# Moving token choice and a modulation group to neighbouring stages, and ordering the first down-weight loads behind the gathers

**Trace summary.** One profiled execution on the slowest core, in us unless ns is written; L12 is line 12 of the kernel. 1 busy time (PEld: TensorE's weight loads), 2 busy tenths in 40 slices (PEclk: granted clock), 3 DMA queues, 4 the chain that ended last, 5 costly groups with the idle time before them and its releaser, 6 DMA issues. The chain is left out here.

```text
span 3771.7 us, 58702 instructions
## 1 busy us (share of the span) xinstructions
PE 3478.3 (92%) x23311; PEld 2979.6 (79%) x23311; DVE 1406.6 (37%) x2339; ACT 1177.4 (31%) x1927; POOL 1107.8 (29%) x758
## 2 busy tenths in 40 slices
PE   5989999996999999996999899897998599999995
PEld 3578888873999999996999888665554599999995
DVE  2246656545111111113444355587443411111112
ACT  3134444421222222223222211564221122222222
POOL 0100000000455555542001111786000255555552
PEclk8999999997999999998999999998998799999998
DMA  8020000137888888884223466655441588888885
GB/s 316 21 66 10 11 10 7 35 118 305 290 288 290 288 290 289 290 287 135 84 82 104 145 233 227 244 182 205 151 162 73 199 290 289 289 289 289 289 289 186
DMA packets 333251, 720.96 MB, mean 191 GB/s; under 512 B 24525, under 2 KB 82338, under 8 KB 314978
## 3 DMA queue, kind: packets, MB, share of 16 engines
q1 hardware_dynamic: 306112, 641.61, 47.1%
q0 software_dynamic: 25504, 73.15, 6.6%
q10 hardware_dynamic: 1538, 4.85, 0.3%
HBM read 621.63 MB, written 97.94 MB: 191 GB/s over the span
## 5 line engine op out<-in xcount | busy, mean ns | idle before, releaser
L1662 POOL TENSOR_TENSOR moe_wd_lo<-moe_wd,moe_wd_hi 128x2048 fp32r<-128x2048 f32 x128 | 575.6, 4527 | 23.7 <-ACT moe_wd_hi L1763 22.9
L1721 PE MATMUL banks<-moe_xT,mix_wg 128*128 128x144 f32 x4096 | 522.1, 287 | 3.4 <-DVE moe_xT L1800 1.8
L1721 PEld LDWEIGHTS banks<-moe_xT,mix_wg 128*128 128x128 f32 x4096 | 514.6, 191 | 6.8 <-issue 4.1
L1721 PE MATMUL banks<-moe_xT,mix_wu 128*128 128x144 f32 x4096 | 517.5, 286 | 0.0
L1721 PEld LDWEIGHTS banks<-moe_xT,mix_wu 128*128 128x128 f32 x4096 | 508.2, 190 | 0.0
L1825 DVE TENSOR_TENSOR moe_hid_p<-moe_sg,banks 128x96 f32<-128x96 f32 (+1 forms) x96 | 23.3, 243 | 934.8 <-ACT moe_sg L1779 934.8
L1763 ACT CAST moe_wd_hi<-moe_wd 128x2048 fp32r<-128x2048 f32 x128 | 236.6, 1897 | 36.6 <-DMA moe_wd<-in_moe_w_down 36.2
L99 PE MATMUL banks<-h_hi,conv_w_hi 128*128 128x384 f32 x576 | 195.1, 339 | 11.9 <-DVE conv_w_lo L2042 11.9
L99 PE MATMUL banks<-moe_wd_hi,moe_hid_hi 128*128 128x512 f32 x512 | 205.8, 402 | 0.0
L101 PE MATMUL banks<-moe_wd_hi,moe_hid_lo 128*128 128x512 f32 x512 | 202.5, 395 | 0.0
L100 PE MATMUL banks<-moe_wd_lo,moe_hid_hi 128*128 128x512 f32 x512 | 202.5, 395 | 0.0
(11 more groups left out here) (492 smaller groups left out, 7112.9 us busy)
## 6 DMA issues: line engine op xcount, KB each, us to landing
mix_wg<-in_moe_w_gate SPq DMA_DIRECT2D x64, 2048.0 KB, 8.0
mix_wu<-in_moe_w_up SPq DMA_DIRECT2D x64, 2048.0 KB, 13.1
moe_wd<-in_moe_w_down SPq DMA_DIRECT2D x64, 2048.0 KB, 18.5
d_hin<-ssmz_h SPq DMA_DIRECT2D x18, 1024.0 KB, 6.3
ssd_hin<-d_hin SPq DMA_DIRECT2D x18, 1024.0 KB, 8.0
ssd_x<-d_xs SPq DMA_DIRECT2D x17, 1024.0 KB, 10.0
topk_m_w<-in_w_mod SPq DMA_DIRECT2D x16, 1024.0 KB, 7.9
room<-d_xs SPq DMA_DIRECT2D x16, 1024.0 KB, 5.7
```

Of the source, the lines that this page charges most:

```text
L1662: pool.tensor_tensor(wd_lo[:, half, ks], wd[:, half, ks], wd_hi[:, half, ks].bitcast(F32), ALU.subtract).then_inc(dlo_ok, 1)
L1721: last = pe.matmul(PS[:, bank, CAP * (f - a):CAP * (f - a + 1)], w[:, f // 4, k, P * (f % 4):P * (f % 4) + P], xT[:, k, :], start=(k == 0) ...
```

**Old kernel.**

| | before |
|---|---|
| median of 3 runs | 3777.27 us (3777.0 to 3778.39) |
| the profiled execution | 3773.32 us, span 3771.7 us |
| mean granted TensorE clock | 0.961 of full speed |
| TensorE matmul (PE) busy | 3478.3 us, 92% |
| VectorE (DVE) busy | 1406.6 us, 37% |
| ScalarE (ACT) busy | 1177.4 us, 31% |
| GpSimd (POOL) busy | 1107.8 us, 29% |
| moved from and to memory | 720.96 MB, mean 191 GB/s |

**Task.**

```python
def modulation(cond, w_mod, b_mod):
    m = jax.nn.silu(cond) @ w_mod + b_mod
    return jnp.split(m, N_MOD, axis=-1)          # shift1, scale1, gate1, shift2, scale2, gate2

def mla_project(h, w_dq, q_norm_g, w_uq, w_dkv, kv_norm_g):
    q = (rms_norm(h @ w_dq, q_norm_g) @ w_uq).reshape(...)
    kv = h @ w_dkv
    ckv = rms_norm(kv[..., :KV_LORA], kv_norm_g)
...
def expert_choice_moe(h, w_router, w_gate, w_up, w_down):
    t = h.reshape(bsz * l, d)
    cap = CAPACITY_FACTOR * (bsz * l) // N_EXPERTS        # 128 sample tokens, 16 prompt tokens
    aff = jax.nn.softmax((t @ w_router).astype(jnp.float32), axis=-1)
    gates, idx = lax.top_k(aff.T, cap)
    xe = t[idx]
    hid = jax.nn.silu(jnp.einsum('ecd,edf->ecf', xe, w_gate)) * jnp.einsum('ecd,edf->ecf', xe, w_up)
    ye = jnp.einsum('ecf,efd->ecd', hid, w_down) * gates[..., None].astype(h.dtype)
    out = jnp.zeros_like(t).at[idx.reshape(-1)].add(ye.reshape(-1, d))
...
for l in range(DEPTH):
    sh1p, sc1p, g1p, sh2p, sc2p, g2p = modulation(c_ctx, w_mod[l], b_mod[l])
    ...
    xs = xs + g1s * os_
    xs = xs + g2s * expert_choice_moe(rms_norm(xs, norm2_g[l]) * (1.0 + sc2s) + sh2s, *moe)
```

**Patch.**

1. The start stage computes modulation group 0 only (before: groups 0 and 1). The projection stage computes groups 1 and 2 (before: 2). Group 1's eight accumulating steps go on TensorE at the end of the three token tiles (3, 3 and 2 steps), group 2's behind them, after group 1's row has been copied and turned. The two sums of squares of a tile share one bank. TensorE's loop over the tiles is unrolled.
2. In layer 1 the choice of the sample tokens moves from the choice stage into the output stage. Block 0 (the prompt) comes last there, so the sample probabilities are complete while the last block's products run. Their layout by expert stands amid those products; the sixteen rounds stand on VectorE around the last residual, norm and prompt probabilities (4, 4 and 8 rounds). Values and positions are carried over in `g.aff`. The choice stage of layer 1 keeps the two prompt rounds. Layer 0 is as before.
3. In the expert stage of both layers the first expert's down weights are asked for only when both of the first gathers have landed.

```diff
         turned, ev_a, ev_d = st.sem("turned"), st.sem("ev_a"), st.sem("ev_d")
-        mod = Modulation(st, g, io, 0, [0, 1], room=[room[:, i] for i in range(2)])
+        mod = Modulation(st, g, io, 0, [0], room=[room[:, i] for i in range(2)])
         PS = g.PS
...
                                            bias=g.shift[:, 0, 0, k, bass.ds(3 * i + u, 1)]).then_inc(ev_a, 1)
-                mod.scalar(act, 1)
...
-                for i, k0, k1 in ((1, 0, 3), (2, 3, 6)):
-                    mod.tensor(pe, 1, k0, k1)
+                for i in (1, 2):
                     for u in range(3):
                         turn_block(i, u)
-                mod.tensor(pe, 1, 6, KD)
-                mod.turn(pe, 1)
...
                         evacuate(i, u)
-                mod.vector(dve, 1)
...
         hi_ok, lo_ok = st.sem("hi_ok"), st.sem("lo_ok")
-        mod = Modulation(st, g, io, 0, [2], room=[m.wo_whole[:, i] for i in range(2)])
+        mod = Modulation(st, g, io, 0, [1, 2], room=[m.wo_whole[:, i] for i in range(2)])
         PS = g.PS
...
                 pe.wait_ge(cache_ok, 2)
-                with pe.Fori(0, NT) as i:
+                for i in range(NT):
                     def project(n):
...
                         pe.wait_ge(sq, NM * i + n1)
+                        if i + j:
+                            pe.wait_ge(rt, 2 * i + j)
                         for n in range(n0, n1):
-                            last = pe.matmul(PS[:, 6 + j, 0:TILE], g.ones[:], sqr[:, n, :], start=(n == n0), stop=(n == n1 - 1))
+                            last = pe.matmul(PS[:, 6, 0:TILE], g.ones[:], sqr[:, n, :], start=(n == n0), stop=(n == n1 - 1))
                         last.then_inc(sums, 1)
...
                     sum_up(1, KQ, NM)
+                    mod.tensor(pe, 0, 3 * i, min(3 * i + 3, KD))
                     pe.wait_ge(kc_ok, i + 1)
...
                 pe.wait_ge(rt, 2 * NT)
-                mod.tensor(pe, 0)
+                mod.turn(pe, 0)
+                mod.tensor(pe, 1)
                 pe.wait_ge(lat_ok, NM * NT + NM)
...
                 pe.transpose(PS[:, 0, P * KKV:P * KKV + ROPE], k2[0:ROPE, 0:P], g.ident[0:ROPE, 0:ROPE]).then_inc(tp, 1)
-                mod.turn(pe, 0)
+                mod.turn(pe, 1)
...
                         act.wait_ge(sums, 2 * i + j + 1)
-                        act.activation(root[:, j, :], PS[:, 6 + j, 0:TILE], ACT.Sqrt, scale=1.0 / width,
+                        act.activation(root[:, j, :], PS[:, 6, 0:TILE], ACT.Sqrt, scale=1.0 / width,
                                        bias=epsc[:]).then_inc(rt, 1)
...
                 mod.scalar(act, 0)
+                mod.scalar(act, 1)
...
                     latents(1, KQ, NM)
+                mod.vector(dve, 0)
                 dve.wait_ge(tp, 2)
                 dve.tensor_copy(outs[:], PS[:, 0, 0:KVR + ROPE]).then_inc(out_ok, 1)
-                mod.vector(dve, 0)
+                mod.vector(dve, 1)
...
+    def part_probabilities(self, dve, part, b0, b1):
+        c, steps = slice(b0, b1), Steps(dve, self.chain, before=3 * part)
+        over = [P, b1 - b0, NE]
+        steps.alone(dve.tensor_reduce(self.mx[:, c], self.logits[:, c], X, ALU.max))
+        dve.tensor_tensor(self.less[:, c], self.logits[:, c], self.mx[:, c].unsqueeze(2).to_broadcast(over),
+                          ALU.subtract).then_inc(self.less_ok, 1)
+        dve.wait_ge(self.ex_ok, part + 1)
+        steps.alone(dve.tensor_reduce(self.tot[:, c], self.ex[:, c], X, ALU.add))
+        steps.alone(dve.reciprocal(self.inv[:, c], self.tot[:, c]))
+        dve.wait_ge(self.clear, 3)
+        dve.tensor_tensor(self.pr[:, c, 0:NE], self.ex[:, c], self.inv[:, c].unsqueeze(2).to_broadcast(over),
+                          ALU.mult).then_inc(self.pr_ok, 1)
+
+    def part_exponentials(self, act, part, b0, b1):
+        act.wait_ge(self.less_ok, part + 1)
+        act.activation(self.ex[:, b0:b1], self.less[:, b0:b1], ACT.Exp).then_inc(self.ex_ok, 1)
+
+    def sample_by_expert(self, pe, banks):
+        pe.wait_ge(self.pr_ok, 1)
+        for b in range(1, NB):
+            half, c = (b - 1) // 4, P * ((b - 1) % 4)
+            last = pe.matmul(self.g.PS[32 * half:32 * half + 32, banks[half], c:c + P], self.pr[:, b], self.g.ident[:], start=True, stop=True)
+            if b in (4, 8):
+                last.then_inc(self.pr_mm, 1)
+
+    def prompt_by_expert(self, pe, bank):
+        pe.wait_ge(self.pr_ok, 2)
+        pe.transpose(self.g.PS[0:32, bank, 0:P], self.pr[:, 0], self.g.ident[:]).then_inc(self.pr_mm, 1)
+
     def exponentials(self, act):
...
+def choice_round(dve, chain, done, values, best, found):
+    dve.max(best, values).then_inc(chain, 1)
+    wait_alone(dve, chain, done + 1)
+    dve.max_index(found, best, values).then_inc(chain, 1)
+    wait_alone(dve, chain, done + 2)
+    dve.match_replace(values, best, values, -1.0).then_inc(chain, 1)
+    dve.wait_ge(chain, done + 3)
+
+
 def choose(nc, g, io, layer, mw):
...
                 def rounds(values, lanes, first, count, before):
-                    steps = Steps(dve, chain, before=before)
                     for i in range(count):
                         best, found = (t[0:lanes, first + 8 * i:first + 8 * i + 8] for t in (vals, at))
-                        steps.did(dve.max(best, values))
-                        wait_alone(dve, chain, steps.base + 3 * i + 1)
-                        steps.did(dve.max_index(found, best, values))
-                        wait_alone(dve, chain, steps.base + 3 * i + 2)
-                        steps.did(dve.match_replace(values, best, values, -1.0))
-                        steps.settle()
+                        choice_round(dve, chain, before + 3 * i, values, best, found)
                 for half in range(2):
...
                     dve.wait_ge(cast, half + 1)
-                rounds(g.aff[:, 0:HALF], LANES, 0, CAP_S // 8, 0)
-                dve.tensor_copy(rows[:, 0:CAP_S], at[:, 0:CAP_S]).then_inc(cast, 1)
+                if layer == 0:
+                    rounds(g.aff[:, 0:HALF], LANES, 0, CAP_S // 8, 0)
+                    dve.tensor_copy(rows[:, 0:CAP_S], at[:, 0:CAP_S]).then_inc(cast, 1)
+                else:
+                    dve.tensor_copy(vals[:, 0:CAP_S], g.aff[:, 0:CAP_S])
+                    dve.tensor_copy(rows[:, 0:CAP_S], g.aff[:, CAP_S:2 * CAP_S]).then_inc(cast, 1)
                 dve.wait_ge(cast, 3)
...
                     mod.vector(dve, 0)
-                rounds(g.aff[0:NE, HALF:HALF + SEQ], NE, CAP_S, CAP_P // 8, 3 * CAP_S // 8)
+                rounds(g.aff[0:NE, HALF:HALF + SEQ], NE, CAP_S, CAP_P // 8, 0 if layer else 3 * CAP_S // 8)
                 dve.tensor_copy(rows[0:NE, CAP_S:CAP], at[0:NE, CAP_S:CAP]).then_inc(cast, 1)
...
+                sp.wait_ge(xs_in, 16)
+                sp.wait_ge(xp_in, 16)
                 load_down(0, 0)
...
         w_dram = io["ssm_w_out"][0]
+        vals, at = st.sb("vals", [LANES, CAP_S]), st.sb("at", [LANES, CAP_S], U32)
+        found, kept_ok = st.sem("found"), st.sem("kept_ok")
         route = Routing(st, g, io, 1, q.wr2)
...
                 pe.wait_ge(route.b_ok, 1)
-                for n in range(1, NB):
+                for n in range(1, LAST):
                     products(n, 0, range(KI), {6: lambda: turn(n - 1), 12: lambda: router(n - 1)})
                     logits(n - 1)
-                    products(n, 1, range(KI), {6: lambda: turn_y(n + 1)} if n + 1 < NB else {})
+                    products(n, 1, range(KI), {6: lambda: turn_y(n + 1)})
+                products(LAST, 0, range(KI), {4: lambda: turn(LAST - 1), 8: lambda: router(LAST - 1), 11: lambda: logits(LAST - 1)})
+
+                def spread():
+                    pe.wait_ge(gated, 2 * LAST)
+                    route.sample_by_expert(pe, (2, 3))
+                products(LAST, 1, range(KI), {5: spread})
                 turn(LAST)
...
                 logits(LAST)
-                route.by_expert(pe)
+                pe.wait_ge(route.aff_ok, 2)
+                route.prompt_by_expert(pe, 2)
...
                         y_root(n + 1)
+                route.part_exponentials(act, 0, 1, NB)
+                act.wait_ge(route.clear, 3)
+                act.wait_ge(route.pr_mm, 2)
+                act.copy(g.aff[32:LANES, 0:HALF], PS[32:LANES, 3, :]).then_inc(route.aff_ok, 1)
                 norm(LAST)
-                route.exponentials(act)
+                route.part_exponentials(act, 1, 0, 1)
...
             def _(dve):
+                def rounds(r0, r1):
+                    for r in range(r0, r1):
+                        c = slice(8 * r, 8 * r + 8)
+                        choice_round(dve, found, 3 * r, g.aff[:, 0:HALF], vals[:, c], at[:, c])
+
                 def gate(n):
...
                         logits(n - 1)
-                    residual(n, 0)
-                    if n + 1 < NB:
+                    if n < LAST:
+                        residual(n, 0)
                         columns(n + 1)
...
```

(15 more changed lines are left out.)

**Estimate beforehand.** TensorE was taken to carry the projection stage and VectorE alone the second token choice. Projection +16.0, start -1.7 and choice -10.0 us sum to +4.3 us: 3781.5 us, range 3774 to 3788.

**Effect.** Change in run time: +0.30%.

| | before | after |
|---|---|---|
| median | 3777.37 us (3774.19 to 3779.23, 9 runs) | 3788.57 us (3786.97 to 3789.8, 9 runs) |
| ratio | | 1.0030, 95% interval 1.0022 to 1.0039 |
| the profiled execution | 3773.32 us, span 3771.7 us | 3788.39 us, span 3786.8 us |

The change costs 11.2 us. The two profiled executions lie 15.1 us apart, because the one of before was 4 us under its own median; its start and projection stages were quick: they ended at 199.95, and the two further traced kernels with the same code in these stages ended them at 199.85 and 203.35. So stages are compared each from its own start.

The account below looks back on a forecast made before the run.

Parts of the forecast that it names:

- step 3: Projection stage: group 2's products and their last four loads keep the 14.7 us they took before (181.09 to 195.79).
- step 4: Start stage: only its tail goes, 1.7 us come back, since the moved group otherwise ran while TensorE waited anyway.
- step 5: Second token choice: rows with their offsets ready at 2943.1 instead of 2953.2, 10.0 us gained.
- The eight moved products add 7.7 us to the token tiles: Projection stage: two accumulating steps take 1.92 us, so the eight moved ones add 7.7 us to the three tiles.
- Group 2's products wait 8.3 us for the row: Projection stage: group 2's products start 8.3 us later, after ScalarE's last casts, the row's copy and its turn on TensorE.
- Later down weights change nothing: Expert stage: waiting with the down weights has no effect, since gate and up loads are queued beside the gathers anyway.
- The strongest way to a slower time: Second choice: gathers under 8 MB of weights in flight land 7.5 us later, giving 3789 us; slower had chance 0.22.

**Why the prediction was wrong: the projection stage costs more than a sum of products and one wait, and the choice gives less.**

The forecast was 3781.5 us (+4.3), the measurement 3788.57 (+11.2). The main cause of the slower time is the move of a modulation group from the start to the projection stage: on its own it took 3794.69 us against 3774.91, +19.8 us. In the traces the projection stage grew by 20.7 us: 7.8 for the moved products, 8.6 for a wait for the moved group's row, 3.9 for slower products and later loads behind it, 0.3 in the rest. The other two parts on their own gained 5.4 us (choice) and 4.7 us (down weights), which doesn't pay for it. The measurement lies 0.6 us above the forecast range of 3774 to 3788. Three steps of the forecast failed: that group 2's products and loads keep their length (step 3), that the start stage gives back its tail (step 4), and that the turn to the expert stage stays as it was (step 5, the largest single miss, 4.9 us).

1. *The eight moved products add 7.7 us to the token tiles.* Right: up to the last tile's fold (its last product before group 2) the stage grew by 7.8 us.
2. *Group 2's products wait 8.3 us for the row.* Group 2's products stand behind the copy and the turn of group 1's row. Right in mechanism and size: 8.6 us in the trace (the forecast's own terms, 187.98 + 0.6 + 0.7 - 181.09, give 8.2). With the row copied ahead of the last casts the stage ended 8.0 us earlier, and the kernel took 3781.75 us, 6.8 us over before instead of 11.2 (the intervals of the two overlap).
3. *Behind that wait the products and their loads take 14.7 us as before.* This step failed: they took 18.6 us. Four traced kernels with the wait took 18.2 to 18.6, three without it 14.7 to 15.4. TensorE had idled for 7.54 us, so its granted clock was 0.57 in the next 4 us, where it had been 1.00, and the first 16 passes took 3.56 us instead of 1.92. The last four loads are each asked for when the products have read a buffer of the ring, so slower products ask later: the fourth request was issued at about 204.4, 5.7 us behind the first product, against 4.0 us before, and the last product itself took 1.94 us instead of 1.07. That explains about 2.5 of the 3.9 us (5.7 - 4.0 and 1.94 - 1.07); why the loads also landed some 1.4 us later stays open. The split is read from the traces, no run isolates it: with the row copied early the first products ran at the full clock, but two more of their loads came late and the stretch took 18.5 us again. The Trainium skill, in "TensorE: Matmul & The Clock Gate", section "Part 1: The HAM clock gate", has two clock states only, 1.2 and 2.4 GHz; the rows agree, with passes at half or at full speed and stretches of 0.50 and 1.00.
4. *The start stage loses only its tail and gives back 1.7 us.* Failed. From the third block's first transpose to the stage's end it took 8.00 us instead of 8.25: 0.25 us came back. The moved group's products had run in TensorE's gaps. Without them TensorE was idle for 2.92 us ahead of the third block's 24 transposes, which then ran at half clock, 5.38 us instead of 2.84, and the copies that wait for them ended 7.1 us behind the first transpose instead of 5.6. In the five traced kernels with the moved group these transposes took 4.1 to 5.4 us and the stage ended 7.4 to 8.0 us behind the first of them; in the three without it 2.8 and 8.3. So the work that the forecast called free because it lay in gaps goes together with a full clock; no run put other work in its place. Counted from the start of the span the stage's end scatters more than the gain forecast (66.3 to 67.5 with the group moved, 66.1 to 68.1 without) and settles nothing.
5. *The choice gains 10.0 us.* The VectorE part was forecast well, even too low: 11.6 us. The forecast took the turn to the expert stage (from the choice's last VectorE instruction to that stage's first) as it was, 1.3 us; it took 6.2 us, which is the step that failed. Before, the gate and up loads were issued under 39 us of rounds; now only two short rounds are left to hide them, and SyncE, which issues four loads of 2 MB, is the last to reach the stage's end. Issued in the next stage, the second pair gave the turn back its 1.3 us and the first products came 4.2 us sooner. Net of the choice: 6.9 us in the trace, 5.4 us timed alone. Small, but not in the forecast: an exponential now stands ahead of the last norm, and ScalarE loads a table before that norm's square root (1.28 us at 2927.22); VectorE waits 1.36 us for the root instead of 0.27.
6. *Later down weights change nothing.* In the whole change it holds: the first gather in layer 1 needs 7.7 us from issue to the first transpose, 7.8 with the choice moved and the down weights not held back, and 7.2 before. But the reason was only half seen. Alone, this part took 3771.67 us against 3776.35, since in layer 1 the gate and up weights had landed and the gather ran without other loads, 4.6 us instead of 7.2. The moved choice puts the gate and up loads beside that gather again, so the two parts don't add up there. The Trainium skill, in "DMA: Bandwidth & Descriptors", section "Issuing engines are not separate DMA queues", says that transfers of all engines end up on the same 16 DMA engines and interleave; the gather's two times agree.
7. *The strongest way to a slower time was a gather landing 7.5 us later.* It didn't: 7.7 us in all, 0.5 us more than before.

The two profiled executions lie 15.1 us apart: +1.2 us at the end of the start stage, +20.7 in the projection stage, -6.9 around the choice, and 0.1 elsewhere. The timed median moved by 11.2 in both series. The 4 us between lie in the kernel before, whose profiled execution was that much under its median; another trace of the same start and projection code ended these stages 3.4 us later (203.35 against 199.95). What makes those stages vary stays open.

**What to carry to other kernels.**

Work that fills an engine's gaps can be worth keeping there: moving it to a stage that this engine bounds costs its full time, plus every wait that the new order brings. When a serial part shrinks, look at what it had been hiding, DMA issue time included, because a stage ends with its slowest engine, the issuing one among them. And time parts alone as well as together: here one gain needed a free queue that the other filled. The two parts that gain were not run together without the part that loses.

**What the runs showed of the hardware that was not expected.**

Issuing a DMA can hold the issuing engine for long. SyncE's first two gate/up loads of 2 MB took 0.38 and 0.58 us to issue, the third 3.91 and the fourth 5.21, while the earlier ones were still moving; the fourth took 5.18 us before, too, where it was hidden. The Trainium skill, in the same section on issuing engines, calls that time usually small relative to the DMA itself; with four 2 MB loads in a row it was not small for the last two (the two up loads took 17.3 us from issue to landing, median). With the second pair issued in the next stage, 6.5 us behind the first load instead of 1.1, its two loads took 0.37 and 3.55 us to issue.

A gather of 128 rows of 4 KB took 4.6 us from issue to use with no other load in flight and 7.2 to 7.9 us beside weight loads.
